# A slot table by matrix products, an early output product and shared gated sums in a two-block transformer kernel

**Trace summary.** How to read it: one execution, slowest core, us unless ns; L and a number is a source line. 1 busy time by engine, 2 the same in 40 slices (tenths; PEclk the granted TensorE clock), 3 DMA queues, 4 the chain that set the end, 5 groups by cost and what they waited for, 6 DMA issues and landing times. The chain is left out here.

```text
span 2174.3 us, 27130 instructions
## 1 busy us (share of the span) xinstructions
PE 2011.3 (93%) x9747; PEld 1423.8 (65%) x9747; DVE 1014.7 (47%) x1707; ACT 709.9 (33%) x963; POOL 98.9 (5%) x205
## 2 busy tenths in 40 slices
PE   7999989999999999879999999999896999999995
PEld 5778768888888877658888888778643333333332
DVE  3443547555535555647555435788725111111114
ACT  3234423343322455523343323446320211111112
POOL 2000110000000000000000000000000110000000
PEclk9999999999999999979999999999998999999998
DMA  8223026333222422213343223421043799999996
GB/s 221 74 60 125 20 78 186 85 102 92 97 97 78 113 64 73 88 34 107 84 111 87 106 97 78 107 78 59 1 160 136 307 394 386 370 357 388 403 392 275
DMA packets 215882, 335.48 MB, mean 154 GB/s; under 512 B 14373, under 2 KB 176493, under 8 KB 194152
## 3 DMA queue, kind: packets, MB, share of 16 engines
q1 hardware_dynamic: 206568, 313.11, 41.6%
q0 software_dynamic: 9216, 21.04, 2.9%
HBM read 326.21 MB, written 19.96 MB: 159 GB/s over the span
## 5 line engine op out<-in xcount | busy, mean ns | idle before, releaser
L1037 PE MATMUL PS<-XS,split 128*128 128x512 f32 (+1 forms) x2304 | 482.3, 372 | 3.6 <-DVE XS L154 3.1
L1037 PEld LDWEIGHTS PS<-XS,split 128*128 128x128 f32 x2304 | 406.4, 188 | 79.2 <-DVE XS L154 3.6
L154 DVE TENSOR_TENSOR split<-ring,split 128x2048 fp32r<-128x2048 f32 x110 | 251.6, 2290 | 275.1 <-ACT split L149 275.0
L2766 PE MATMUL PS<-moe_raw,moe_x 128*64 128x512 f32 x1152 | 266.7, 614 | 31.4 <-ACTq L2864 30.8
L149 ACT CAST split<-ring 128x2048 fp32r<-128x2048 f32 x110 | 209.5, 1905 | 198.1 <-PE PS L1073 110.8
L2766 PEld LDWEIGHTS PS<-moe_raw,moe_x 128*64 128x64 f32 x1152 | 82.6, 141 | 197.2 <-issue 155.9
L2931 DVE TENSOR_TENSOR XT<-PS,W 64x512 f32<-64x512 f32 x36 | 25.0, 695 | 284.2 <-ACT W L2870 284.2
L1073 PE MATMUL PS<-split,XS 128*128 128x512 f32 x672 | 152.6, 389 | 0.0
L1073 PEld LDWEIGHTS PS<-split,XS 128*128 128x128 f32 x672 | 126.1, 188 | 26.2
L2791 PE MATMUL PS<-moe_raw,moe_h 128*64 128x512 f32 x576 | 130.7, 595 | 0.6 <-issue 0.6
L1118 ACT ACTIVATE W<-PS,taps 128x512 f32<-128x512 f32 x88 | 67.2, 775 | 143.6 <-PE PS L1037 143.5
(11 more groups left out here) (442 smaller groups left out, 2426.7 us busy)
## 6 DMA issues: line engine op xcount, KB each, us to landing
moe_raw<-in_expert_w_gate SPq DMA_DIRECT2D x56, 1024.0 KB, 8.8
moe_raw<-in_expert_w_up SPq DMA_DIRECT2D x56, 1024.0 KB, 11.0
moe_raw<-in_expert_w_down SPq DMA_DIRECT2D x56, 1024.0 KB, 10.3
ring<-in_w_up SPq DMA_DIRECT2D x88, 512.0 KB, 5.2
ring<-in_w_down SPq DMA_DIRECT2D x44, 512.0 KB, 4.1
ring<-in_w_in SPq DMA_DIRECT2D x24, 512.0 KB, 5.4
ring<-in_w_in_even SPq DMA_DIRECT2D x32, 256.0 KB, 5.2
ring<-in_w_in_odd SPq DMA_DIRECT2D x16, 512.0 KB, 5.2
```

The source lines that it names most:

```text
L154: return dve.tensor_tensor(lo, raw, hi.bitcast(F32), ALU.subtract)
L1037: mm = pe.matmul(PS[:, b + q, rows], w[:, c, q, :], x_half(k, high)[:, c, rows], start=(c == 0 and m == 0), stop=(c == KC - 1 and m == 2))
L2766: mm = pe.matmul(PS[64 * side:64 * side + 64, t, :], xT[:, at, 64 * t:64 * t + 64], raw[:, BUFFER[t], 2 * phase + side, 512 * c:512 * c + ...
```

**Old kernel.**

| What | Before |
|---|---|
| measured, median of 3 | 2171.95 us |
| the profiled execution | 2176.08 us, span 2174.3 us |
| TensorE busy, share of the span | 2011.3 us, 93% |
| VectorE, ScalarE, GpSimd busy | 1014.7, 709.9, 98.9 us |
| 1566 to 1580 us: TensorE busy, granted clock | 4.79 of 14 us, 0.76 |
| 1580 to 1648 us: TensorE busy, granted clock | 65.19 of 68 us, 0.97 |
| 1648 to 1670 us: VectorE busy, TensorE clock | 17.54 of 22 us, 0.60 |
| 1670 to 1712 us: DMA share, rate | 0.34, 123 GB/s |
| 1712 to 1760 us: DMA share, rate | 0.98, 399 GB/s |
| 1811 to 2132 us: DMA share, rate | 0.96, 385 GB/s |
| 2147 to 2160 us: VectorE busy | 11.84 of 13 us |

**Computes.**

```python
def hybrid_mixer(h, ...):                    # conv branch u, mLSTM branch hm (4 heads of 128)
    z = h @ w_in + b_in
    u = conv_a * sigmoid(conv_gate)
    u = silu(layernorm(causal_depthwise_conv(u, conv_w, conv_b), conv_ln_g, conv_ln_b))
    ht = mlstm_chunkwise(q, k, v, i_pre, f_pre)
    hm = normalised_per_head(sigmoid(o) * ht) * mlstm_norm_g
    return concat([u, hm]) @ w_out           # "out2": 512x1024 by 1024x1024

def hierarchical_moe(h, ...):                # 4 groups of 8 experts, top 2 in the best group
    expert_id, gate = route(h)               # two of 32 experts for each token
    for e in range(32):                      # gate, up: 1024x512; down: 512x1024
        y[rows of e] = (silu(x_e @ w_gate[e]) * (x_e @ w_up[e])) @ w_down[e]
    return gate1 * y1 + gate2 * y2           # then the residual and a final rmsnorm
```

**Patch.** The output product now starts with chunks 4 to 6 of tile 0, while the last head and the convolution's norm are finished; tiles 0 and 1 take chunks 4 to 7 first and 0 to 3 after. The convolution's norm takes its four tiles together, with a bank for each. In the routing, the slot table is a sum of eight products of one-hot matrices on TensorE, without DRAM; block 1's rows come by an indirect DMA, and the two halves of block 0 by one-hot products one after the other. The first pair's down product stands ahead of the other lane's second gate and up product. At the end, three of the eight gated row sums are a scaling on ScalarE and an addition on GpSimd, and the row loads go 3, 0, 2, 1.

```diff
 OFF = [0, 512, 896, 1152]
+OUT2_PAIR = (2, 0, 2, 0)
...
@@ mix_out_stage, tensor
-        for s, v in ready:
-            pe.wait_ge(s, v)
-        for t in range(NT):
-            if beside:
-                beside(pe, t)
-            if t >= 2:
-                pe.wait_ge(tail.summed, t - 1)
-            for c in range(KC):
+        def product(t, chunks):
+            for c in chunks:
...
+        def finish(t):
+            if t == 0:
+                pe.wait_ge(hy.c_out, 4)
+            product(t, range(4)).then_inc(tail.product, 1)
+
+        pe.wait_ge(hy.y_out, 3)
+        product(0, (4, 5, 6))
+        hy.turn_last_y(pe)
+        for t in range(NT):
+            hy.turn_back(pe, t)
+        pe.wait_ge(hy.y_out, 4)
+        product(0, (7,))
+        product(1, (4, 5, 6, 7))
+        finish(0)
+        finish(1)
+        tail.turn(pe, 0)
+        for t in (2, 3):
+            pe.wait_ge(tail.summed, t - 1)
+            product(t, (4, 5, 6, 7))
+            finish(t)
...
@@ hybrid_stage, scalar and vector
+        act.wait_ge(s.c_varied, 1)
+        act.activation(cst[:, :, 8], cst[:, :, 7], ACT.Sqrt, bias=k.eps_rms).then_inc(s.c_rooted, 1)
         leave_y(HL - 1)
-        root(2)
-        root(3)
-        leave_back(2)
-        leave_back(3)
+        act.wait_ge(s.c_back, NT)
+        for c in range(4):
+            leave_back(c)
...
+        for t in range(1, NT):
+            count_c(t)
+        dve.drain()
         for t in range(NT):
-            norm_c(t)
+            mm = dve.bn_aggr(cst[:, t, 6:8], cst[:, t, 0:6])
+        mm.then_inc(s.c_varied, 1)
+        norm_c()
@@ moe_stages, routing on vector
-        block_places(dve, 0, lane_iota)
+        block_places(dve)
         count_blocks(dve)
-        second_iota = cmpb[:, 0:P]
-        dve.tensor_scalar(second_iota, lane_iota, 64.0, None, ALU.add)
-        dve.drain()
-        block_places(dve, 1, second_iota)
-        to_rows(dve)
         dve.wait_ge(s.sums_turned, 1)
         dve.tensor_copy(tables[0:32, :], PS[0:32, 3, 192:512]).then_inc(s.tabled, 1)
+        to_rows(dve)
+        dve.wait_ge(s.slots_found, 1)
+        found_slots = PS[:, 2, 0:NB]
+        dve.tensor_scalar(idx, found_slots, float(EMPTY), None, ALU.add)
...
@@ to_rows
+        for n in range(2 * NT):
+            dve.tensor_scalar(in_block[:, n, :], e_iota, blk[:, n:n + 1], pick_f[:, n:n + 1], ALU.is_equal, ALU.mult)
+        dve.drain()
+        for n in range(2 * NT):
+            mm = dve.tensor_scalar(in_row[:, n, :], slot_iota, at_row[:, n:n + 1], None, ALU.is_equal)
+        mm.then_inc(s.slots_ready, 1)
@@ route_gpsimd
-        for j in range(2):
-            for t in range(NT):
-                pool.indirect_dma_start(slot_tok, bass.IndirectOffsetOnAxis(
-                    ap=place_i[:, 4 * j + t:4 * j + t + 1].bitcast(U32), axis=0),
-                    pick_i[:, 4 * j + t:4 * j + t + 1], None).then_inc(s.scattered, 16)
-        pool.wait_ge(s.scattered, 128)
-        pool.dma_start(idx, slot_tok.rearrange("(p n) o -> p (n o)", p=P)).then_inc(s.idx_in, 16)
...
+        pool.wait_ge(s.idx_made, 1)
         pool.wait_ge(s.h_saved, 64)
@@ experts_gpsimd
-        pool.wait_ge(s.x_turned, 4)
-        gather(2)
-        save(0)
-        with pool.Fori(3, n) as b:
+        pool.wait_ge(s.x_turned, 2)
+        gather(1)
+        with pool.Fori(2, n) as b:
@@ experts_tensor, pair
             turn_mid(i, 0)
+            if first:
+                pe.wait_ge(s.tabled, 1)
+                pe.wait_ge(s.idx_made, 1)
+                down(i, 0, 6 * i + 5)
             gate_up(i, 1, PHASE_B, 6 * i + 4)
             if last:
                 turn_gates()
-            if first:
-                pe.wait_ge(s.tabled, 1)
-            down(i, 0, 6 * i + 5)
+            if not first:
+                down(i, 0, 6 * i + 5)
             turn_mid(i, 1)
...
@@ experts_tensor, start
-        rows_x(0, 0)
+        rows_x(0)
+        rows_x(1)
         turn_first(0)
-        pe.wait_ge(s.xh_out, 1)
-        gate_up(0, 0, PHASE_A, 1)
         pe.wait_ge(s.summed, 1)
...
-        rows_x(0, 1)
+        pe.wait_ge(s.xh_out, 1)
+        gate_up(0, 0, PHASE_A, 1)
+        turn_first(1)
         gate_up(0, 0, PHASE_B, 2)
-        turn_first(1)
-        rows_x(1, 0)
-        rows_x(1, 1)
+        find_slots()
@@ experts_scalar, body and end
+            if last:
+                act.wait_ge(s.gates_spread, 1)
+                scale_rows(3, y1, g1)
+                scale_rows(3, y2, g2)
             keep(i, 0)
...
+        scale_rows(2, y2, g2)
         keep(end, 1, last=s.end_kept)
@@ the end
+    def end_gpsimd(pool):
+        for n, (t, y) in enumerate(((3, y1), (3, y2), (2, y2))):
+            pool.wait_ge(s.rows_scaled, n + 1)
+            pool.tensor_tensor(X[:, t, :], X[:, t, :], y[t], ALU.add).then_inc(s.rows_added, 1)
+            pool.drain()
+
     def end_vector(dve):
         dve.wait_ge(s.gain_in, 16)
-        for t in range(NT):
+        for t in range(NT - 2):
...
+            if t == 2:
+                dve.wait_ge(s.rows_added, 3)
+                dve.scalar_tensor_tensor(X[:, t, :], y1[t], g1[:, t:t + 1], X[:, t, :], ALU.mult, ALU.add)
...
     def end_sync(sp):
         sp.wait_ge(s.all_saved, 1)
-        for t in range(NT):
+        for t in (3, 0, 2, 1):
```

More of the change, by code:

```diff
@@ L712, in mix_out_stage @@
     tail = norm_tail(k, name, gains, mode)
+    hy = k.hybrid
     def sync(sp):
@@ L731, in tensor @@
                 for half in range(2):
-                    mm = pe.matmul(k.PS[:, 2 * (t % 2) + half, :], YT[:, c, t * P:(t + 1) * P],
-                                   w[:, 512 * half:512 * half + 512], start=(c == 0), stop=(c == KC - 1))
-                if t == NT - 1 and c % 2 == 1 and c < KC - 1:
+                    mm = pe.matmul(k.PS[:, OUT2_PAIR[t] + half, :], YT[:, c, t * P:(t + 1) * P],
+                                   w[:, 512 * half:512 * half + 512], start=(c == 4), stop=(c == 3))
+                if t == NT - 1 and c % 2 == 1 and c != 3:
                     mm.then_inc(k.freed[slab[0]], 1)
[L736 to L741, removed]
+            return mm
+        def finish(t):
[17 more added lines that the diff above has]
+            finish(t)
+            if t == NT - 1:
+                pe.drain().then_inc(k.freed[slabs[1][0]], 1)
+            tail.turn(pe, t - 1)
+            if t == 2:
+                k.logits(pe, 0)
+            else:
+                k.logits(pe, 1)
         tail.turn(pe, NT - 1)
@@ L822, in norm_tail @@
     st = k.stat
-    pair = (lambda t: 2 * t) if split else (lambda t: 2 * (t % 2))
+    pair = (lambda t: 2 * t) if split else (lambda t: OUT2_PAIR[t])
     turn_pair = (0, 0, 4, 6) if name in ("even", "odd") else (0, 2, 4, 6) if split else (4, 4, 4, 4)
@@ L1697, in hybrid_stage @@
     sig = [W[:, 10376:10888], W[:, 11432:11944]]
-    unorm = [W[:, 8320:8832], W[:, 8832:9344]]
+    unorm = [W[:, 8320:8832], W[:, 8832:9344], W[:, 4096:4608], W[:, 4608:5120]]
+    cst = W[:, 15888:15928].rearrange("p (t n) -> p t n", t=NT)
     wide = k.chan[:, 0:124].rearrange("p (t n) -> p t n", n=4)
@@ L1721, in hybrid_stage @@
      s.last_conv) = (k.sem("hy_" + n) for n in names)
-    k.hy_y_out, k.hy_c_out = s.y_out, s.c_out
+    k.hybrid = hybrid = Namespace()
+    hybrid.y_out, hybrid.c_out = s.y_out, s.c_out
     xt_ready, x_ready = k.xt_ready, k.x_ready
@@ L1835, in turn_acc @@
         def turn_acc(t):
-            if t > 1:
-                pe.wait_ge(s.c_normed, t - 1)
+            if t == 0:
+                pe.wait_ge(s.vo_raw, 8)
+            if t == 2:
+                pe.wait_ge(s.y_out, 3)
             for c in range(4):
-                mm = pe.transpose(PS[:, 6 + t % 2, c * P:(c + 1) * P], acc[:, c, t * P:(t + 1) * P], k.ident)
+                mm = pe.transpose(PS[:, 4 + t, c * P:(c + 1) * P], acc[:, c, t * P:(t + 1) * P], k.ident)
             mm.then_inc(s.c_turned, 1)
[L1843 to L1846, removed]
-            for t in range(NT):
-                mm = pe.transpose(PS[:, 1, t * P:(t + 1) * P], on[:, t, :], k.ident)
-            mm.then_inc(s.y_turned, 1)
         def convolve_last():
@@ L1884, in tensor @@
             else:
+                pe.wait_ge(s.kept, 2 * HL)
+                turn_y(pe, h - 1)
                 convolve_last()
@@ L1889, in tensor @@
                     at = COL[j] + (i - j) * P
-                    mm = pe.matmul(PS[:, 3 - 3 * (i // 2), 256 * (i % 2):256 * (i % 2) + 129], wt[:, at:at + P],
+                    mm = pe.matmul(PS[:, value_bank(h, i), 256 * (i % 2):256 * (i % 2) + 129], wt[:, at:at + P],
                                    v[:, h % 2, j, 0:129], start=(j == 0), stop=(j == i))
             mm.then_inc(s.valued, 1)
-            if h > 0:
-                turn_y(h - 1)
+            if 0 < h < HL - 1:
+                turn_y(pe, h - 1)
             if h + 1 < HL:
@@ L1898, in tensor, with value_bank, turned_y, turn_y @@
         pe.wait_ge(s.acc_done, 4)
[L1899 to L1905, removed]
```

(159 more changed lines are left out.)

29 lines of the change are left out of this document (9 added, 20 removed).

**Estimate beforehand.** Three stretches in series were taken to bound the kernel: TensorE's output product, the weight stream's start (experts bound by DMA) and VectorE at the end. 11 + 8 + 3 = 22 us less gave 2150 us, likely 2143 to 2162.

**After the run.** New time over old: 0.989, so faster.

The changed kernel takes 2147.38 us (median of four runs, 2141.99 to 2154.03) against 2170.98 us before: 23.6 us less, a ratio of 0.989 with a 95% interval of 0.9859 to 0.9921. The profiled execution took 2148.55 us; its span is 2146.8 us, against 2174.3.

A forecast was written before the change was run, and what follows sets the result against it.

The forecast's parts named there:

- the output product: TensorE's stretch after the last value product: early chunks, an earlier norm and a closed gap were to save about 11 us.
- an earlier weight stream: Start of the experts' weight loads: transfers stand still for about 8 us; the stream was expected about 8 us earlier.
- the end: VectorE's eight gated row sums, 1.4 us each: three leave for idle engines, one stays for later, saving 3 us.
- the joint norm: Ahead of the output product: the wait for the convolution's norm was to end some 2 us sooner.
- three chunks done early: Gap between the last value product and first output product: three chunks put into it, worth 5.2 us.
- the gap between tiles 0 and 1: Second gap in the output product, about 3.5 us between the products of two tiles, which the change was to close.
- the earlier place of the down product: First pair of experts: the down product moves ahead of one more product, 3.6 us, for an earlier weight stream.
- block 1's one-hot products: Routing, ahead of the weight stream: these products, 7.09 us, were to leave TensorE's path.
- The slower way that the forecast named: Block 1's gather holds the first pair by 13 us, low TensorE clock costs 12 more: 2175 us; slower by over 0.5%: 0.04.

**Why the prediction was right, and where it was not.**

The forecast was 2150 us, 22 us less, in three terms: 11 us from the output product, 8 from an earlier weight stream and 3 from the end. The kernel took 2147.38 us, 23.6 less. Total and order of the terms were right; the first was too small, the third had the wrong sign. That the total fits so well is in part luck: the output product gave 3 us more than forecast, the end 5 less, and of the 27.5 us between the two profiled executions 5.3 arose ahead of the last value product and are not counted as the change's.

**Main cause: the output product, 14 us.** From the last value product to the residual sum behind the last output product the kernel before needed 81.0 us, the changed one 66.8, and with this part alone, the joint norm included, put back 81.0 again, at 2163.02 us against 2147.38 (ratios to the kernel before of 0.9968 and 0.989, the intervals apart). The forecast counted 5.2 us for three chunks done early, 2 for the joint norm and 3.5 for the gap between tiles 0 and 1. The run that multiplied those chunks later needed 72.8 us, so they are worth 6.0; the other 8.2 are nearly all found in the two chains: 2.5 (the products after the norm begin 14.3 us after the last value product in that run, 16.9 in the kernel before), 3.4 for the gap, and 2.0 that the forecast left out. Tile 1's product took 15.70 us before and tile 2's, right behind it, 13.74. TensorE was hardly at work for some 3 us ahead of tile 1's product (busy 0.88 of 3.43 us), and the granted clock from 1597 to 1600 us was 0.60, so part of that product ran at the 1.2 GHz level. The rows of before, by stretch (TensorE's busy time first, the granted clock third from the end), and tile 2's product on the chain:

```profile
1593.57:1597.00 3.43, 0.88 (x9) 0.64 (x7) 1.29 (x2) 2.96 (x9) 0.00 (x0) 1.00 0.69 201
1597.00:1600.00 3.00, 3.00 (x4) 1.22 (x5) 0.26 (x2) 2.56 (x4) 0.00 (x0) 0.60 1.02 429
```

```profile
1613.57 13.74 PE PS L732 x32
```

The step that was off is the size of the gap: closing it gave its 3.4 us and the slow start behind it.

**The weight stream, some 7 us.** The forecast said that the transfers stand still for about 8 us until the load behind the first down product is issued, and that the stream comes some 8 us earlier when products leave TensorE's path ahead of it. The hole nearly closes: 0 GB/s in 8 us before, 269 GB/s, at a DMA share of 0.67, in the stretch that answers to it. By 80 us after the first one-hot product 2.8 MB more have been moved, 7.2 us at the 0.389 MB/us of the rest, and with the old routing and the old first pair the last gate product comes 6.1 us later. The 10.1 us between the two profiled executions include some 4 by which two kernels with the same old routing differ (463.1 and 459.1 us from the first one-hot product to the last gate product), so the size is known to a few us only, and the forecast's 8 lie within that. One step of the reasoning is not borne out: the earlier place of the down product. With that place alone put back, the first down weights were issued 2.7 us later, and yet 23.6 MB had been moved by 80 us, not 23.3, and the last gate product came 3.3 us earlier, in one run. So the gain comes from the rest of that part and not from this order. That it is block 1's one-hot products, 7.09 us of TensorE in the kernel before, fits: without them, and with the down product in its old place, the first down weights are issued 32.6 us after the first one-hot product, and 39.1 with the old routing. It was not tested alone: putting back the products, the slot table or the gather one at a time was not tried, since they hang together.

**The end, -1.9 us instead of +3.** The forecast let three of the eight gated row sums on VectorE leave for engines that are idle, and took them as free there; this is the step that failed. GpSimd was idle, but it does not work beside VectorE's gates (the gated row sums): they take turns. The first addition ends at 2120.41 and the gate that began at 2119.30 ends 1.08 us later; each further gate ends 1.09 us behind the addition it met (2123.70 to 2124.79, 2126.99 to 2128.08), and each further addition ends 2.2 us behind the gate it met. So a sum that costs VectorE 1.36 us became an addition of 2.2 us in the same sequence. With the additions on VectorE every gate took 1.28 us; with the whole old end put back the stretch from the last gate product to the last output's issue was 37.7 us, not 39.6. The forecast also took all rows as landed: the new load order brings tile 1, which VectorE needs second, last, 21.4 us after the last gate product, and VectorE then waited 2.34 us for it where GpSimd did not hold it up. The sums of the end therefore start no earlier than before (26.7 us after the last gate product, 26.6 with the old end), and one gate, moved behind them, is added. With the additions on VectorE the same four gates were done 24.0 us after the last gate product, against 26.7 beside GpSimd, so the turns alone took back 2.6 us. The end's cost is far below the scatter of the times and shows in the traces alone.

The Trainium skill, page "SBUF — State Buffer", section "Who interferes with whom", states that a VectorE instruction with two SBUF inputs contends with a GpSimd instruction that reads SBUF, and calls the port pair that the two engines share "an exclusive lock". The trace agrees: gates and additions finish in strict turns, a gate of 1.28 us lasting up to 3.22.

**Risks that did not come.** The slower way that the forecast named was a gather that holds the first pair by 13 us and a low clock through the first products for 12 more. Neither came: the gather was issued at 1673.96 and its rows were being transposed at 1685.06, right behind the second lane's activation, and the granted clock was 1.00 from 1571 to 1624 us.

**What to carry to other kernels.**

Work that needs only part of an accumulation's inputs can be put into the wait for the rest: here three of eight chunks, a joint norm and a changed order of chunks took 14 us off, with the closed gap also giving back a slow start of TensorE. When a stage is bound by its stream of weights, look for the product that the first reload waits for and take work out of TensorE's path ahead of it, and measure the lead in bytes some way into the stream, since the lead of an early issue can be lost again. An idle GpSimd is no free second VectorE: before sums are moved there, see whether VectorE has instructions with two SBUF inputs at that moment, and that the new order of loads serves the one who needs them first.

**What the runs showed of the hardware that was not expected.**

VectorE and GpSimd excluded each other for whole instructions: 128x1024 gates of 1.28 us lasted 2.19, 3.21 and 3.22 us beside additions of 2.35, 3.04 and 3.12 us, and with the additions moved off GpSimd all lasted 1.28 us. The addition alone is the slower one: 2.35 us on GpSimd for the first, hardly disturbed one, 1.23 us on VectorE.
